# Moving a third of each attention step's filler matmuls behind the products with values

## What was changed

The filler of a step is split. Two thirds of the units (rounded up) stay between `tri(s)` and `z(s+2)`. One third (rounded down) is handed out after `av(s)`, that is just ahead of `tri(s+1)`. The second call of `give` passes over the gaps that the first one stops at. Before the step on the meta tokens takes its banks, a group of filler that is half done is finished. All matmuls and their operands are the same as before.

```diff
             emit("exp3", s)
-            give(rate(starts[c + 1] - 3 - s), True)
+            units = rate(starts[c + 1] - 3 - s)
+            give(units - units // 3, True)
             if c < 2 and s + 2 == starts[c + 1]:
                 give(10 ** 6, False)
             if s + 2 < NS:
                 emit("z", s + 2)
             if s + 1 < NS:
                 emit("ln", s + 1)
                 emit("ones", s + 1)
             if is_meta(s):
+                if part[0]:
+                    give(DEPTH[fill[0][1]] - part[0], False)
                 for hq in range(4):
                     whole("MV", c, hq)
             elif steps[s][1] % 2 == 1:
                 emit("av", s)
                 if last(s):
                     emit("odrain", s)
+            give(units // 3, False)
             if dec[0][0] != "K":
                 sample_item(dec.pop(0))
```

## The program it belongs to

```python
def stick_breaking(q, k, v, bias, q_pos, k_lo):
    z = jnp.einsum('bqhd,bkhd->bhqk', q, k) * (HEAD_DIM ** -0.5)
    z = z + bias[None, :, None, None]
    mask = (s_idx[None, :] < q_pos[:, None]) & (s_idx[None, :] >= k_lo)
    log_beta = jax.nn.log_sigmoid(z)
    log_1m = jnp.where(mask, jax.nn.log_sigmoid(-z), 0.0)
    suffix = lax.cumsum(log_1m, axis=3, reverse=True) - log_1m
    w = jnp.where(mask, jnp.exp(log_beta + suffix), 0.0)
    return jnp.einsum('bhqk,bkhd->bqhd', w, v)
...
    h = rms_norm(x, norm_mix)
    q, k, v, bg, cg, xc, ga, gb = split_projection(h, w_in)
    o_att = stick_breaking(...)
    y_conv = bg * short_conv(cg * xc, conv_w)
    x = x + (sigmoid(ga) * (o_att @ w_att_out) + sigmoid(gb) * (y_conv @ w_conv_out)) @ w_o
    x = x + swiglu(rms_norm(x, norm_ffn), w_gate, w_up, w_down)
    y = rms_norm(x, norm_final)
```

## The kernel as it stood

| | |
|---|---|
| median of three runs | 1666.65 us (1664.59 to 1667.97) |
| span of the profiled execution, slowest core | 1661.2 us (all cores 1641.6 to 1661.2) |
| TensorE busy in matmuls | 1352.5 us, 81% of the span |
| VectorE, ScalarE, GpSimd busy | 56%, 42%, 39% |
| share of TensorE in the chain that ended last | 51% |
| TensorE busy in us 200 to 400 of the span | 78.3 of each 100 us, granted clock 0.90 to 0.91 |
| TensorE busy in us 600 to 800 | 78.0 and 88.8 of 100 us, granted clock 0.93 |
| VectorE busy in us 200 to 400 | 91 and 92 of 100 us |

### One profiled run, no edit

How to read it: one execution, slowest core, us unless ns; L and a number is a source line. 1 busy time by engine, 2 the same in 40 slices (tenths; PEclk the granted TensorE clock), 3 DMA queues, 4 the chain that set the end, 5 groups by cost and what they waited for, 6 DMA issues and landing times.

```text
span 1661.2 us, 23020 instructions; the slowest of 8 cores (1641.6 to 1661.2 us)
## 1 busy us (share of the span) xinstructions
PE 1352.5 (81%) x6852; PEld 551.0 (33%) x6852; DVE 934.5 (56%) x1505; ACT 701.7 (42%) x852; POOL 652.6 (39%) x516
## 2 busy tenths in 40 slices
PE   3989878776478686889777677989567799999998
PEld 2434323222123132323222223434223344444443
DVE  5765889997379798778745465422112244211123
ACT  3311747764467676777655553211001222111111
POOL 1001878887346687777645502223244000000000
PEclk9989979988789899989988997999788899999999
DMA  9622435445746755556599929548999632444131
GB/s 216 127 79 103 148 122 174 142 159 127 195 114 156 223 186 184 171 186 210 161 157 188 184 70 237 125 101 188 166 164 166 129 127 102 102 77 77 26 102 64
DMA packets 71469, 238.18 MB, mean 143 GB/s; under 512 B 8934, under 2 KB 9190, under 8 KB 66998
## 3 DMA queue, kind: packets, MB, share of 16 engines
q0 software_dynamic: 45648, 145.47, 42.1%
q1 hardware_dynamic: 25702, 91.24, 15.8%
HBM read 280.27 MB, written 34.74 MB: 190 GB/s over the span
## 4 chain that ended last, share of the span: by engine, by line
PE 51%; DMA 15%; DVE 13%; issue 12%; ACT 5%; POOL 2%; SPq 1%; DVEq 0%; another core or an unknown queue 0%; ACTq 0%; POOLq 0%
PE ps L889 17%; PE ps L894 10%; DMA arena<-cache_v,arena 7%; PE ps L867 6%; PE ps L842 4%; DVE arena L1161 4%; DMA arena<-cache_k,arena 4%; DVE arena L1163 2%; PE ps L927 2%; PE ps L962 2%; DMA arena<-x1s 2%; PE ps L870 2%; PE ps L828 2%; DMA arena<-x 1%; PE ps L950 1%
## 5 line engine op out<-in xcount | busy, mean ns | idle before, releaser
L1487 POOL TENSOR_TENSOR arena<-arena 128x1024 f32<-128x1024 f32 x128 | 302.3, 2362 | 131.1 <-DVE arena L1172 69.3
L889 PE MATMUL ps<-arena 128*128 128x512 bf16 (+1 forms) x1760 | 327.9, 344 | 0.0
L867 PE MATMUL ps<-arena 128*128 128x512 bf16 x768 | 208.3, 420 | 39.7 <-DVE arena L1332 17.6
L1030 ACT ACTIVATE arena<-ps,arena 128x1024 f32<-128x1024 f32 (+1 forms) x160 | 163.9, 1025 | 106.8 <-PE ps L927 52.8
L889 PEld LDWEIGHTS ps<-arena 128*128 128x128 bf16 x1760 | 148.3, 99 | 176.5 <-issue 20.1
L1365 DVE TENSOR_TENSOR arena<-ps,arena 128x512 bf16<-128x512 f32 (+1 forms) x110 | 62.5, 584 | 255.1 <-PE ps L889 230.9
L1056 ACT ACTIVATE arena<-ps,arena 128x1024 bf16<-128x1024 f32 (+1 forms) x160 | 164.4, 1028 | 98.1 <-PE ps L963 74.3
L1128 ACT ACTIVATE arena<-ps 128x512 f32<-128x512 f32 (+1 forms) x110 | 56.4, 512 | 347.2 <-PE ps L889 294.5
L1429 POOL DMA_INDIRECT arena<-cache_v,arena x128 | 123.8, 967 | 166.4 <-PE ps L854 123.8
L1179 DVE TENSOR_REDUCE arena<-arena 128x16 f32<-128x1024 f32 x128 | 155.3, 1213 | 32.1 <-POOL arena L1487 32.0
L1042 ACT ACTIVATE arena<-arena 128x1024 bf16<-128x1024 f32 (+1 forms) x160 | 154.5, 966 | 30.0 <-DVE arena L1163 23.0
(11 more groups left out here) (142 smaller groups left out, 1528.4 us busy)
## 6 DMA issues: line engine op xcount, KB each, us to landing
arena<-w_gu POOLq DMA_DIRECT2D x22, 1024.0 KB, 9.0
arena<-wmb SPq DMA_DIRECT2D x24, 768.0 KB
arena<-x SPq DMA_DIRECT2D x32, 512.0 KB, 11.8
arena<-x1s SPq DMA_DIRECT2D x32, 512.0 KB, 5.1
x1s<-arena SPq DMA_DIRECT2D x16, 512.0 KB
y<-arena SPq DMA_DIRECT2D x16, 512.0 KB, 3.0
arena<-w_m POOLq DMA_DIRECT2D x8, 768.0 KB, 13.1
wmb<-arena SPq DMA_DIRECT2D x8, 768.0 KB, 10.8
```

Source lines behind the costliest of these rows:

```text
L867: return pe.matmul(out, w[:, off + n, :], rhs[:, n, :], start=st, stop=sp_)
L889: return pe.matmul(out[:, 0:nn], w[:, 0 if kd == "fg" else 1, n, (f % 2) * 128:(f % 2) * 128 + 128], h2[:, n, c0:c0 + nn], start=st, stop=sp_)
L1030: act.activation(e_t[s % 2][:, :, cols(s):512], pz(s)[:, :, cols(s):512], AF.Exp, bias=sbb[:, h:h + 1]).then_inc(e_made, 1)
L1487: pool.tensor_tensor(k3, k3, qb_t.unsqueeze(1).broadcast_to([128, TK, 512]), ALU.mult).then_inc(k_multiplied, 1)
```

## On the chip

New time over old: 1.038, so slower.

The changed kernel takes 1731.92 us (median), against 1665.85 us before: a ratio of 1.038 (95% interval 1.034 to 1.042), or some 63 us more. A few executions fell in a disturbed state of the chip, with a lower clock on one die; they are left out of every ratio.

What follows compares the result with a forecast made beforehand. No engine is full in the attention sweep; TensorE's in-order queue was taken to set most steps. 15 us more from the split minus 7 us gained at the logarithm waits gave 8 us more, about 1675 us (1658 to 1691 in 8 of 10 cases).

Steps and rivals of the forecast that it cites:

- The change moves cover from the second place to the first.: Attention sweep: filler cover moves from TensorE's wait ahead of the scores (20.6 us) to that ahead of the triangular sums (45.3 us).
- these 16 waits: TensorE's waits ahead of the triangular sums for the logarithm, 45.3 us in the sweep; filling them was to gain 7 us.
- 0.3 to 0.4 us more in each step that TensorE sets, 50 steps, 15 us.: First three chunks, six to eight units: moved units delay the next sums; half of 99 steps, 15 us more.
- With ten units nothing is lost in the last chunk.: Last chunk: seven units stay ahead of the scores and end about 678.1, the exponential at 677.87; no loss.
- The other side: First chunks: TensorE's small waits are VectorE's, earlier scores give ScalarE slack; 1656 us; chance of faster 0.24.

## Looking back

### Why the prediction was wrong

**The main cause.** The kernel became 63 us slower (1665.85 to 1731.92 us) because the second hand-out of filler, behind the products with values, also hands out what rides with the filler: the merge's sigmoids, which go into ScalarE's in-order queue, and the drains, which go into VectorE's. With the filler split as in the change but the twelve sigmoids kept where they stood, the kernel took 1680.57 us: 50 of the 63 us are gone. The prediction costed only the matmuls that move, and put the passing over gaps and what it lets through at nothing. (The differences here are taken from ratios to runs of the kernel before made beside each kernel, not from these medians; between two changed kernels they are uncertain by some 8 to 10 us.)

**"The change moves cover from the second place to the first."** This is where it went wrong. It was taken that the long waits of the triangular sums for the logarithm, 2.8 us each on average, stay and get two or three matmuls of 0.22 us put into them, 7 us in all. Ten of these 16 waits, 39.6 of their 45.3 us, are the sigmoids: ScalarE spends 4.5 us on a table load, a sigmoid and a second table load, and whatever stands behind them waits. The change put the sigmoid behind the logarithm and ahead of the next two exponentials. TensorE's wait for the logarithm fell from 47.6 to 4.7 us over the whole span, and its wait for the second exponential ahead of the scores rose from 20.6 to 117.7 us, of which 74.2 us stand behind the twelve sigmoids.

**What the 50 us are made of.** Three things were measured.
- Three of the twelve sigmoids follow their gates with no pause. With the pause, and so also the old place, given back to these three alone the changed kernel took 1716.90 us, 13 us less. That a missing pause is dear was seen without any filler moved: with all twelve pauses taken out of the kernel before, it took 1711.01 us, 42 us more, as ScalarE waited for VectorE's copy and held the attention chain with it.
- In the steps of the sample group's softmax, late groups and their drains stood ahead of it on VectorE and TensorE, and the sigmoid ahead of its exponential on ScalarE. With the softmax put first the changed kernel took 1713.18 us, 15 us less; with the filler left whole in the seven steps from 65 to 71 instead, it took 1716.56 us, 13 us less.
- The late place of a sigmoid is cheap as long as no filler is moved: with all twelve sigmoids behind the logarithm and the filler unsplit, the kernel took 1676.74 us, 6 us more.

These were taken one at a time and need not add. The starts of the second exponential in each step show where the 50 us lie (47.7 in the profiled executions, changed kernel against the one with the sigmoids in place): 20.0 us in the eight steps from 65 to 72, with one sigmoid and the first softmax; 26.5 us behind them, over ten sigmoids, 2.5 to 3.3 us each; 1.2 us ahead of them. The three sigmoids without a pause cost no more there (7.5 us) than the five ahead of them (12.5 us), so in the changed kernel the missing pause is not shown to be the reason. The late place costs 2.5 us or more a sigmoid with the filler split and about 0.5 us with the filler whole (6 / 12; 1.1 by the starts); that it is dearer because less filler stands ahead of the scores is likely, but was not tried.

**The clock** takes a share. In the attention sweep TensorE was busy for 644 us instead of 634 with the same matmuls, since it ran at half clock behind the longer stops (239 us of the sweep at half clock instead of 186); the other 54 us of the 64 are idle time. No run took the clock apart from the stops that cause it.

**"0.3 to 0.4 us more in each step that TensorE sets, 50 steps, 15 us."** The cost of the split itself was measured with the sigmoids in place: 13 us. But the agreement is partly luck. The step's price was right: in a quiet pair of steps of the third chunk the times went from 3.36 and 3.16 us to 3.80 and 3.40 us, 0.34 us a step. The place was wrong: the first two chunks, 50 steps, lost 1.3 us in that run, as other steps gave back what these lost (in one, 6.34 us became 4.91); the third chunk lost 5.2 us and the last, put at nothing, 9.8. That the steps which gave time back are those that wait for VectorE or a transfer was taken, not shown. Of the 16 us that this kernel's profile lost over the sweep, some 8 came from three places: the two steps in which an output projection begins (6.5 and 4.7 us more, of which 3.4 and 3.2 us are given back in the next step) and the last three steps (3.6 us). At the projections the pause lasts only until the second hand-out, and TensorE meets a sum on GpSimd that is not ready: in the whole span it waited 13.8 us for it with the sigmoids in place, 14.0 us in the changed kernel, and 9.7 us before.

**"With ten units nothing is lost in the last chunk."** With the sigmoids in place it lost 10 us (6.5 by its beginning, 16.3 by its end), half of it in two of the places just named; in the change it lost 30 us. The cover of seven matmuls was enough, as forecast: steps with ten units took 3.88 and 4.54 us in both kernels. But only the first twenty or so of the 65 steps have ten units. With nine, six stay ahead of the scores, and quiet steps went from 3.66 and 4.32 us to 3.83 and 4.49 us; and what comes between the matmuls was not looked at.

**The other side.** Forecast as the strongest rival was a gain through slack for ScalarE, 1656 us. No part of it was seen: the wait for the logarithm fell by 4 us once the sigmoids stood in place.

### What to carry to other kernels

When work is moved in a list that several in-order engines walk, ask for each engine what moves with it: a drain, a sigmoid, a small product. Such an item in the queue of an engine that carries the critical chain blocks everything behind it from the moment it is reached until its input is ready, so its place must be behind the input's landing and not just behind the input's start. A pause written for one call per step no longer holds when a second call is put into the same step. And before filling a long wait with cover, find what the releasing engine does during it: 39.6 of the 45.3 us in these 16 waits were ScalarE's table loads and sigmoids, which no matmul shortens.

### What was not expected of the hardware

Stops of 4 to 7 us on TensorE drag the clock down behind them: three matmuls of 512 columns took 0.81 us ahead of a stop of 5.30 us and 1.49 us behind it, the two behind a stop of 3.77 us took 1.01 us for 0.59, and in a stretch of 20 us with 13.45 us of matmuls the granted clock was 0.66 (at 1.2 GHz for two thirds of it and at 2.4 GHz for the rest), against 1.00 with 19.31 us of them. And moving twelve sigmoids behind the logarithm, so that TensorE's long waits moved from the sums to the scores, changed the time by only 6 us with the filler whole, while taking the twelve pauses ahead of them away cost 42 us.
